# VectorE makes the low parts of all 375 units of weights in a two-block transformer kernel

**Trace summary.** How to read it: one execution, slowest core, us unless ns; L and a number is a source line. 1 busy time by engine, 2 the same in 40 slices (tenths; PEclk the granted TensorE clock), 3 DMA queues, 4 the chain that set the end, 5 groups by cost and what they waited for, 6 DMA issues and landing times.

```text
span 1197.2 us, 17705 instructions
## 1 busy us (share of the span) xinstructions
PE 1151.9 (96%) x7518; PEld 1042.9 (87%) x7518; DVE 699.4 (58%) x768; ACT 554.9 (46%) x719; POOL 134.3 (11%) x99
## 2 busy tenths in 40 slices
PE   6999999989899999999999999999999998999998
PEld 5999988877789889998889999888987986999986
DVE  5665644579726765565475575454747537665643
ACT  5544443553743444444354454444746435544441
POOL 1000001434310100000030000014232003000000
PEclk9999999999899999999999999999999999999999
DMA  8756655544443475656576566538344533756550
GB/s 296 222 174 194 181 180 159 163 160 126 133 126 127 141 243 178 178 175 195 175 224 216 159 212 193 187 130 303 129 158 156 197 106 128 222 179 194 177 175 36
DMA packets 112335, 209.71 MB, mean 175 GB/s; under 512 B 8688, under 2 KB 18048, under 8 KB 112128
## 3 DMA queue, kind: packets, MB, share of 16 engines
q1 hardware_dynamic: 109568, 198.60, 52.6%
q0 software_dynamic: 2688, 9.98, 2.6%
HBM read 207.50 MB, written 1.05 MB: 174 GB/s over the span
## 4 chain that ended last, share of the span: by engine, by line
PE 82%; DVE 9%; ACT 3%; POOL 2%; issue 2%; DMA 1%; DVEq 0%; POOLq 0%; ACTq 0%
PE pair L395 81%; DVE w_lo L1273 3%; PE pair L399 2%; DVE xr L1299 1%; ACT w_hi L916 1%; DVE work L1520 1%; DVE work L1537 1%; POOL stat L1819 1%; DMA pre_gain<-in_ffn_norm 1%; ACT xr L922 0%; DVE top L1535 0%; DVE xr L1469 0%; DVE xr L1549 0%; POOL xr L1909 0%; POOL xr L1907 0%
## 5 line engine op out<-in xcount | busy, mean ns | idle before, releaser
L1273 DVE TENSOR_TENSOR w_lo<-stage,w_hi 128x1024 fp32r<-128x1024 f32 x351 | 436.7, 1257 | 280.2 <-ACT w_hi L916 278.1
L916 ACT CAST w_hi<-stage 128x1024 fp32r<-128x1024 f32 (+1 forms) x375 | 387.7, 1047 | 341.1 <-PE pair L395 332.8
L395 PE MATMUL pair<-h_hi,w_hi 128*128 128x256 f32 x1504 | 429.9, 286 | 2.8 <-POOL w_lo L1801 1.4
L395 PE MATMUL pair<-h_lo,w_hi 128*128 128x256 f32 x1504 | 426.9, 284 | 0.0
L395 PE MATMUL pair<-h_hi,w_lo 128*128 128x256 f32 x1504 | 426.8, 284 | 0.0
L395 PEld LDWEIGHTS pair<-h_hi,w_hi 128*128 128x128 f32 x1504 | 290.0, 193 | 7.7 <-issue 5.0
L395 PEld LDWEIGHTS pair<-h_lo,w_hi 128*128 128x128 f32 x1504 | 290.0, 193 | 0.3
L395 PEld LDWEIGHTS pair<-h_hi,w_lo 128*128 128x128 f32 x1504 | 289.9, 193 | 0.0
L395 PE MATMUL pair<-w_hi,f_hi 128*128 128x512 f32 x352 | 139.5, 396 | 0.0
L395 PE MATMUL pair<-w_hi,f_lo 128*128 128x512 f32 x352 | 139.2, 396 | 0.0
L395 PE MATMUL pair<-w_lo,f_hi 128*128 128x512 f32 x352 | 139.2, 395 | 0.0
(11 more groups left out here) (254 smaller groups left out, 918.6 us busy)
## 6 DMA issues: line engine op xcount, KB each, us to landing
stage<-in_ffn_w_gate SPq DMA_DIRECT2D x88, 512.0 KB, 4.6
stage<-in_ffn_w_up SPq DMA_DIRECT2D x88, 512.0 KB, 4.3
stage<-in_ffn_w_down SPq DMA_DIRECT2D x88, 512.0 KB, 4.0
stage<-in_w_in SPq DMA_DIRECT2D x52, 512.0 KB, 4.4
stage<-in_w_out SPq DMA_DIRECT2D x16, 512.0 KB, 4.0
stage<-in_xa_wkv SPq DMA_DIRECT2D x16, 512.0 KB, 4.4
stage<-in_xa_wq SPq DMA_DIRECT2D x8, 512.0 KB, 4.2
stage<-in_xa_wo SPq DMA_DIRECT2D x8, 512.0 KB, 3.7
```

The source lines that it names most:

```text
L395: return e.matmul(o, l, r, start=start, stop=stop, skip_group_check=True)
L916: e.copy(m.w_hi[u % STAGES][:, 0:w], m.stage[u % STAGES][:, 0:w]).then_inc(s.hi, 1)
L1273: e.tensor_tensor(m.w_lo[slot][:, 0:w], m.stage[slot][:, 0:w], m.w_hi[slot][:, 0:w].bitcast(F32), ALU.subtract).then_inc(s.lo, 1)
```

**Old kernel.**

- median of 3 runs: 1200.49 us (1198.18 to 1200.86)
- profiled execution, its own time: 1199.03 us
- its span: 1197.2 us
- TensorE busy: 1151.9 us (96%)
- VectorE busy: 699.4 us (58%), 768 instructions
- ScalarE busy: 554.9 us (46%)
- GpSimd busy: 134.3 us (11%), 99 instructions
- chain that ended last: TensorE 82%, VectorE 9%, ScalarE 3%, GpSimd 2%

**Reference program.**

```python
def swiglu_ffn(x, g, w_gate, w_up, w_down):
    h = rms_norm(x, g)
    return (jax.nn.silu(h @ w_gate) * (h @ w_up)) @ w_down
...
        x = x + 0.5 * swiglu_ffn(x, ffn1_norm[l], ffn1_w_gate[l], ffn1_w_up[l], ffn1_w_down[l])
        h = rms_norm(x, mix_norm[l])
        (aq, ak, av, iq, ik, iw, mx, mv, mi, mf, mo, ga, gb) = split_columns(h @ w_in[l])
...
        ya = dsa_attention(q, k, v, iq, ik, iw)
        yb = mlstm_branch(mx, mv, mi, mf, mo, conv_w[l], conv_b[l], w_mq[l], w_mk[l],
                          b_i[l], b_f[l], m_head_norm[l])
        merged = jax.nn.sigmoid(ga) * (ya @ w_proj_a[l]) + jax.nn.sigmoid(gb) * (yb @ w_proj_b[l])
        x = x + merged @ w_out[l]
        x = x + 0.5 * swiglu_ffn(x, ffn2_norm[l], ffn2_w_gate[l], ffn2_w_up[l], ffn2_w_down[l])
```

**Modification.** The set `by_pool`, the semaphore `lop` and GpSimd's subtractions are gone. VectorE makes every low part, in the order of the units and at the `lo_to` calls that were there; GpSimd keeps its other work. The loads and TensorE wait on one semaphore for all units.

```diff
-        self.lo_at, n_lo = [], {False: 0, True: 0}
-        for u in range(self.n):
-            n_lo[u in self.by_pool] += 1
-            self.lo_at.append(n_lo[u in self.by_pool])
...
-def lo_sem(s, plan, u):
-    return (s.lop if u in plan.by_pool else s.lo), plan.lo_at[u]
...
         if u >= STAGES:
-            e.wait_ge(*lo_sem(s, plan, u - STAGES))
+            e.wait_ge(s.lo, u - STAGES + 1)
...
-            e.wait_ge(*lo_sem(s, plan, u))
+            e.wait_ge(s.lo, u + 1)
...
     def lo_to(n):
         for u in range(done[0], min(n, plan.n)):
-            if u in plan.by_pool:
-                continue
             w, slot = plan.width(u), u % STAGES
             e.wait_ge(s.hi, u + 1)
...
-    def lop_to(n):
-        for u in range(done[0], n):
-            if u not in plan.by_pool:
-                continue
-            w, slot = plan.width(u), u % STAGES
-            e.wait_ge(s.hi, u + 1)
-            e.tensor_tensor(m.w_lo[slot][:, 0:w], m.stage[slot][:, 0:w], m.w_hi[slot][:, 0:w].bitcast(F32), ALU.subtract).then_inc(s.lop, 1)
-        done[0] = max(done[0], n)
...
     root(1, 0)
-    lop_to(plan.M1 + 2)
     root(1, 1)
...
     gain(2, "ffn2_norm")
-    lop_to(U + 28)
     e.wait_ge(s.c_mix, 64)
...
-    lop_to(U + 39)
...
-    lop_to(U + 18)
     e.wait_ge(s.pow2, 1)
```

More of the change, by code:

```diff
@@ L85 @@
     x0 x1 ident par gain c_mix alibi poolc mem gpost out load0 load1 load2 load3 load4 load5
-    hi lo lop used half pow zero pow2
+    hi lo used half pow zero pow2
     sq ms rt xr tr nhi nlo xup
@@ L205, in __init__ @@
     def __init__(self, d, m):
-        self.units, self.by_pool = [], set()
+        self.units = []
         self.F, self.DOWN = [], []
@@ L210, in kn, with add, whole @@
             return w.rearrange("(k p) n -> p k n", p=P)
-        def add(block, w, n0, k0, k1, share=False):
-            if share and k0 % 4 == 0:
-                self.by_pool.add(len(self.units))
+        def add(block, w, n0, k0, k1):
             self.units.append(Unit(block, k0, k1, [(slice(0, P), slice(0, block.nw), kn(w)[:, k0:k1, n0:n0 + block.nw])]))
-        def whole(w, K, n0, nw, form, hi, lo, pair, share=False):
+        def whole(w, K, n0, nw, form, hi, lo, pair):
             kc = min(K, UNIT // nw)
@@ L220, in whole @@
             for k0 in range(0, K, kc):
-                add(b, w, n0, k0, min(K, k0 + kc), share)
+                add(b, w, n0, k0, min(K, k0 + kc))
         def ffn(n, gate, up, down, pairs):
@@ L252, in __init__ @@
         whole(w_in, DC, IN["iq"], 512, "cols", *h, 1)
-        whole(w_in, DC, IN["mx"], 512, "cols", *h, 0, True)
-        whole(w_in, DC, IN["mv"], 512, "rows", *h, 1, True)
-        whole(w_in, DC, IN["mo"], 512, "rows", *h, 0, True)
+        whole(w_in, DC, IN["mx"], 512, "cols", *h, 0)
+        whole(w_in, DC, IN["mv"], 512, "rows", *h, 1)
+        whole(w_in, DC, IN["mo"], 512, "rows", *h, 0)
         for name in ("ga", "gb"):
             for b in range(2):
-                whole(w_in, DC, IN[name] + 512 * b, 512, "cols", *h, 1 - b, True)
+                whole(w_in, DC, IN[name] + 512 * b, 512, "cols", *h, 1 - b)
         va = d["w_proj_a"].rearrange("(g j q) n -> g q j n", g=2, j=4)
@@ L278, in __init__ @@
         whole(w_in2, DC, 0, 512, "cols", *h, 3)
-        whole(w_in2, DC, 512, 512, "cols", *h, 0, True)
-        whole(w_in2, DC, 1536, 512, "cols", *h, 3, True)
+        whole(w_in2, DC, 512, 512, "cols", *h, 0)
+        whole(w_in2, DC, 1536, 512, "cols", *h, 3)
         for k in (4, 6):
@@ L294, in __init__ @@
         self.n = len(self.units)
-        for u in (self.M1, self.F[1], self.F[2], self.M2, self.XA, self.F[3]):
-            self.by_pool.add(u + 1)
         self.load_at, total = [], [0] * STAGES
@@ L1784, in gpsimd_program @@
 def gpsimd_program(e, s, m, d, plan):
-    done, chained = [0], [0]
+    chained = [0]
     def link(ins):
@@ L1862, in gpsimd_program @@
     root(2, 0)
-    lop_to(plan.F[1] + 2)
     root(2, 1)
@@ L1868, in gpsimd_program @@
     root(3, 0)
-    lop_to(plan.F[2] + 2)
     root(3, 1)
@@ L1880, in gpsimd_program @@
     root(5, 0)
-    lop_to(plan.M2 + 2)
     post_root(0, 1)
@@ L1911, in gpsimd_program @@
     root(6, 0)
-    lop_to(plan.XA + 2)
     post_root(1, 1)
@@ L1920, in gpsimd_program @@
     root(7, 0)
-    lop_to(plan.F[3] + 2)
     post_root(2, 1)
```

**Outcome.** Run time stayed within half a per cent, down by 0.46%.

| | before | after |
|---|---|---|
| median of six runs | 1200.03 us | 1194.89 us |
| ratio to before | | 0.9954, 95% interval 0.9933 to 0.9974 |
| profiled execution, its own time / span | 1199.03 / 1197.2 us | 1195.06 / 1193.3 us |
| VectorE busy | 699.4 us, 768 instructions | 706.3 us, 792 |
| GpSimd busy | 134.3 us, 99 instructions | 69.0 us, 75 |

The kernel became faster by 0.46%, about 5 us. One of the six runs after, 2724.93 us at a granted clock of 0.42, is left out of the ratio; it counts in the median, which without it is 1194.72 us, and the other five lie between 1192.12 and 1195.96 us.

What follows compares the result with a forecast made beforehand. TensorE, busy for 96% of the span, was taken to bound the kernel. About 1 us from mixer 1 and about 2 us from six borders summed to -3 us, 1197.5 us, range 1192.5 to 1202.

Steps and rivals of the forecast that it cites:

- VectorE's two-input work and GpSimd's subtractions run one after the other: Whole kernel: VectorE's two-operand work stands still while GpSimd subtracts; the forget gate's 4x256 step took 5.51 us.
- a unit on GpSimd costs more shared time than it saves: Whole kernel: a GpSimd subtraction (2671 ns) costs the two engines more than VectorE's own, about 1.15 us undisturbed.
- mixer 1 gives about 1 us: Mixer 1 as a whole, from its first matmuls to behind the gated convolution: about 1 us gained.
- The term for the gate chain: Forget gate in mixer 1: some 5 us of stall back, two or three units paid, about 3 us.
- TensorE's wait of 1.9 us for the scan goes: Mixer 1, forget gate: TensorE's wait for VectorE's scan, 1.9 us, should go.
- let the gated convolution come 2 us earlier: Mixer 1: the convolution that TensorE waits 5.9 us for comes about 2 us earlier.
- the units leave the index and mask chain about even: Mixer 1, up to the convolution: four or five units add about 5 us, stalls of about 2, 2 and 0.7 go.
- they cost 1.2 us behind the convolution: Mixer 1, after the convolution: one unit between attention probabilities and mLSTM weights loses 1.2 us.
- the six borders give 2 us: Six stage borders: 0.3 to 0.5 us gained at each, about 2 us in all.
- one border's first subtraction, 3.30 us: Stage borders: VectorE's first subtraction, 3.30 us beside GpSimd, shrinks by up to 2.2 us at each of six.
- the sum of -3 us: Whole kernel: about 1 us from mixer 1 and about 2 us from the borders, giving 1197.5 us.
- The way to a slower time, serial units on the path: VectorE's serial chains: a sixth of 27.6 us added work stays, returned stalls fall idle, 1205 us; slower had chance 0.17.

**Why the prediction was right in direction, near in size partly by luck, and wrong in where.**

The change made the kernel 0.46% faster (1200.03 to 1194.89 us), where 1197.5 us had been forecast with a range of 1192.5 to 1202. The main cause is one place: in mixer 1, GpSimd's subtractions stood in the way of a short chain of VectorE (the forget gate's step, its scan and one subtraction on 4x256 elements) that TensorE waits for. The stretch around it, from the mixer's first 72 matmuls to its first index eviction, fell from 47.97 to 42.66 us, by 5.3 us; in the two profiled executions all other stretches together cost 1.4 us, 0.5 of it at the start, before any unit that changed hands. With only these four of GpSimd's units given back the kernel took 1199.85 us, with only the other twenty 1194.94 us, where the kernel before took 1199.15 us. The stretch took 47.97 to 49.47 us in the three kernels in which GpSimd subtracted beside the chain, and 42.65 to 42.68 us in the three in which it did not.

**That VectorE's two-input work and GpSimd's subtractions run one after the other: right.** It was argued from VectorE instructions that were long while GpSimd ran. The gate step went from 5.50 to 0.41 us, the scan from 2.81 to 0.68 us, an index product (TENSOR_SCALAR, 128x256) from 2.49 to 0.35 us. Four subtractions of GpSimd whose result nobody used brought the loss back at once (1200.32 us), so it is their running and not the work's owner that counts. The Trainium skill says on the page SBUF — State Buffer, section Who interferes with whom, that a VectorE instruction with two inputs in SBUF contends with a GpSimd instruction that reads SBUF, and that the order of issue decides who blocks. The trace agrees with the first. On the order it agrees at the border into mixer 1: GpSimd came second, and its subtraction took 3.35 us where others took 2.4, while VectorE's took its usual 1.22. At the gate step it does not: VectorE's step waited from 238.81 us, GpSimd's second and third subtraction started at 239.26 and 241.63 us, and the step ended behind both, at 244.31 us. What was drawn from it, that a unit on GpSimd costs more shared time than it saves, holds for the four units of the gate chain alone: the other twenty made no difference that the time shows.

**That mixer 1 gives about 1 us: wrong, it gave 4.9 us.** The term for the gate chain was too small. The forecast said that TensorE's wait of 1.9 us for the scan goes, and let the gated convolution come 2 us earlier; counted from the mixer's first matmuls it came 5.9 us earlier, 5.3 of them by the gate chain. Three parts had to be added: waits for the scan and the instruction behind it, 1.86 + 0.20 us; a wait of 1.4 us for a low part that GpSimd itself made: it began it only at 236.92 us, behind an instruction of its own of 4.38 us, and took 2.3 us for it, where VectorE takes 1.15; and 1.6 us of lower clock, as the 72 matmuls behind the pause ran at a granted clock of 0.85 before and 1.00 after. The last two stood in the profile before (a wait `POOL w_lo` of 1.4 us, a clock of 0.85) and were left out of the sum. They add up to 5.1 of the 5.3 us. When GpSimd ran for nothing, the wait of 1.4 us stayed away and the loss was as large, as the two pauses before the matmuls were longer (1.2 + 1.9 us) and the clock lower (0.73).

**That the units leave the index and mask chain about even: right; that they cost 1.2 us behind the convolution: about half of it.** From the gate chain to the convolution 0.6 us were gained. Behind it 1.0 us was lost, but the unit between the attention probabilities and the mLSTM weights accounts for 0.5 of it: from the last masked attention scores to TensorE's work on those weights 9.52 us became 10.06, and it was 10.06 us in each of the four kernels in which VectorE made the units there, 9.52 in the two in which GpSimd did. Another 0.4 us lies in the 72 matmuls behind the convolution, which took 12.12 us at a granted clock of 0.74 instead of 11.73 at 0.77; why is not shown.

**That the six borders give 2 us: wrong, they cost 0.5 us.** The stretches that end behind the borders grew by 0.5 us in sum. The forecast took one border's first subtraction, 3.30 us, for all six. It holds for three: those into mixer 2, the cross attention and the last FFN, whose stretches gave 0.0, 0.4 and 1.0 us. At the other three VectorE's subtraction was first and took 1.22 us; GpSimd's ran while VectorE waited 1.5 to 1.6 us for the high part of `h`, and was nearly free. These are VectorE's and GpSimd's instructions at the border into mixer 1, before and then after:

```profile
199.05 1.22 DVE L1273 TENSOR_TENSOR w_lo<-stage,w_hi 128x1024 fp32r<-128x1024 f32 x1
201.89 1.29 DVE L1307 TENSOR_TENSOR h_lo<-pair,h_hi 128x512 fp32r<-128x512 f32 x2 [1.62 <-ACT h_hi L936]
203.32 2.36 DVE L1273 TENSOR_TENSOR w_lo<-stage,w_hi 128x1024 fp32r<-128x1024 f32 x2
...
199.16 3.35 POOL L1801 TENSOR_TENSOR w_lo<-stage,w_hi 128x1024 fp32r<-128x1024 f32 x1 [1.56 <-ACT w_hi L916]
```

```profile
199.54 1.22 DVE L1258 TENSOR_TENSOR w_lo<-stage,w_hi 128x1024 fp32r<-128x1024 f32 x1
202.38 1.29 DVE L1292 TENSOR_TENSOR h_lo<-pair,h_hi 128x512 fp32r<-128x512 f32 x2 [1.62 <-ACT h_hi L923]
203.59 3.48 DVE L1258 TENSOR_TENSOR w_lo<-stage,w_hi 128x1024 fp32r<-128x1024 f32 x3
```

The third subtraction in a row lengthens the border by 0.9 us. One subtraction more costs as much at the second FFN (0.9 us) and less at the third (0.25 us). With GpSimd at the borders alone these stretches went back to their old lengths, and the kernel took 1194.35 us.

So it is in part luck that the sum of -3 us came near the measured -5 us: the 4 us missed in the mixer outweighed the 2.5 us that were promised at the borders and did not come. The way to a slower time, serial units on the path, existed (0.9 + 0.9 us at two borders, 0.5 us in mixer 1), and was smaller than the returned waits.

**What to carry to other kernels.**

Before work is shared out to GpSimd, look at what VectorE does at that moment, not at busy shares: beside a small two-input chain that TensorE waits for, four GpSimd units cost about 5 us, while moving twenty others made no difference in the time (their gains and losses, of up to 1 us a stretch, about cancelled). When a wait of TensorE is priced, look also at the granted clock of the matmuls behind it and at every wait in the same stretch, not the longest alone. A row from one border or stage may be carried to its siblings only after the order of the engines was looked at in each.

**What the runs showed of the hardware that was not expected.**

GpSimd's subtractions that follow each other without a pause held VectorE through the ends of two of them: in the kernel before, the second of the three starts at 239.26 us and is 2.41 us long, and VectorE's step, waiting from 238.81 us, ended only at 244.31 us, behind the third. In the kernel whose GpSimd subtracted for nothing, each subtraction waited for a semaphore of the one before; there the same step, waiting from 241.89 us, was done in 1.48 us, right behind the subtraction that was under way (241.20 us, 1.90 us long); the scan was then held by the next one (243.24 us, 1.90 us long). That the semaphore makes the difference is not shown, as those subtractions read one buffer twice and were shorter.

Not all of VectorE's work is held: a MAX8 or MATCH_REPLACE8 on 128x256 elements took 0.43 and 0.41 us both beside GpSimd's subtraction at 287.21 us and after the change, while a TENSOR_SCALAR with one tensor input, beside the subtraction at 275.03 us, was held for 2 us (2.49 us, and 0.35 after the change).

In the kernel before, TensorE's pauses of 1.86 and 0.20 us were followed by 3.3 us at a granted clock of 0.50, and its 72 matmuls took 11.23 us instead of 9.63. With only the four units on GpSimd one pause of 2.0 us came before them, and they took 12.85 us; with GpSimd subtracting for nothing, pauses of 1.2 and 1.9 us, and they took 12.74 us. So pauses of about the same length, 2 us, cost 1.6 us of clock in one kernel and 3.2 us in another.
